# Tile 0's keys and probabilities transposed on TensorE in a fused decoder layer, with a new instruction order

### What does this kernel compute?

```python
h = rms_norm(x, norm_g[l])
proj = h @ w_in[l]
u_lru, q_gla, k_gla, v_gla, g_lr, q_xa, gate = jnp.split(proj, split_points, axis=-1)
u = causal_depthwise_conv(u_lru, conv_w[l], conv_b[l])
y_lru = rg_lru(u, lru_w_a[l], lru_b_a[l], lru_w_i[l], lru_b_i[l], lru_lambda[l])
y_gla = gla(q_gla, k_gla, v_gla, g_lr, gla_w_g2[l], gla_b_g[l], gla_norm_g[l])
mem_n = rms_norm(mem, mem_norm_g[l])
y_xa = memory_cross_attention(q_xa, mem_n, w_mem_kv[l])
y = jnp.concatenate([y_lru, y_gla, y_xa], axis=-1) * jax.nn.silu(gate)
x = x + y @ w_out[l]
...
# inside gla: the state's update contracts over the positions of a chunk of 64
kv = jnp.einsum("bnjhk,bnjhv->nbhkv", k * jnp.exp(cum_last - cum), v)
...
# inside memory_cross_attention: p (4 heads, 256 memory tokens) is contracted over the tokens
p = jax.nn.softmax(scores, axis=-1).astype(vh.dtype)
o = jnp.einsum("bhsm,bmhd->bshd", p, vh)
```

### What was edited?

For tile 0 alone, the transposing transfers `trk(0)`, `tp(0, 0)` and `tp(0, 1)` are gone from SyncE's queue. TensorE transposes the four 128x128 blocks of `KD` (`ktr`) and the eight of `P` (`ptr`, once for each half) into the PSUM bank that it also uses for the hidden state's transposes, and VectorE copies the bank to `KTM` (`kte`) or `PT` (`pte`). Later tiles keep their transfers, with their semaphores counted from tile 1. The lists of steps of all engines are ordered anew, in the head, the loop and the tail: for example SyncE's queue begins with the two halves of tile 0's input, and GpSimd issues the small loads of `CST` and `WGL` ahead of the first piece of weights. The diff, cut to its core (the lists of TensorE's head in full, of the others in part):

```diff
--- before.py
+++ after.py
@@ -155,6 +155,7 @@
         a_tap0, d_tap, p_ub, a_tr, a_ti = sem("a_tap0"), sem("d_tap"), sem("p_ub"), sem("a_tr"), sem("a_ti")
         a_ea, a_sq, a_lnm, a_exm, p_bx, d_scan, p_hst, y_lru = sem("a_ea"), sem("a_sq"), sem("a_lnm"), sem("a_exm"), sem("p_bx"), sem("d_scan"), sem("p_hst"), sem("y_lru")
         d_nx, a_enx, a_lnx, d_sp, d_cum, a_eq, a_ek, p_dec = sem("d_nx"), sem("a_enx"), sem("a_lnx"), sem("d_sp"), sem("d_cum"), sem("a_eq"), sem("a_ek"), sem("p_dec")
+        d_kte, d_pte = sem("d_kte"), sem("d_pte")
         d_qz, d_kd, s_ktm, d_atm, d_upd, p_sbf = sem("d_qz"), sem("d_kd"), sem("s_ktm"), sem("d_atm"), sem("d_upd"), sem("p_sbf")
         a_gsq, a_gln, a_grs, p_gx, y_gla = sem("a_gsq"), sem("a_gln"), sem("a_grs"), sem("p_gx"), sem("y_gla")
@@ -340,9 +341,26 @@
                     m = e.matmul(out=PB[b][:, h * 128:(h + 1) * 128], lhsT=KD[:, h // 2, j * 128:(j + 1) * 128], rhs=QZ[:, h, j * 128:(j + 1) * 128], start=True, stop=True)
                 m.then_inc(full[b], 1)
 
+            def ktr(t):
+                b = begin(("ktr", t), RT, (d_kte, t + 1))
+                e.wait_ge(d_kd, t + 1)
+                for i in range(2 * NSUB):
+                    m = e.transpose(out=PTB[:, i * 128:(i + 1) * 128], in_=KD[:, i // NSUB, (i % NSUB) * 128:(i % NSUB + 1) * 128], identity=IDN)
+                m.then_inc(full[b], 1)
+
+            def ptr(t, j):
+                b = begin(("ptr", t, j), RT, (d_pte, NSUB * t + j + 1))
+                e.wait_ge(d_nrm, NSUB * t + j + 1)
+                for i in range(8):
+                    m = e.transpose(out=PTB[:, i * 128:(i + 1) * 128], in_=P[:, i // 2, (i % 2) * 128:(i % 2 + 1) * 128], identity=IDN)
+                m.then_inc(full[b], 1)
+
             def kv(t):
                 bs = [begin(("kv", t, hf), RB, (d_upd, NCH * t + 3 + hf)) for hf in range(2)]
-                e.wait_ge(s_ktm, 16 * (t + 1))
+                if t == 0:
+                    e.wait_ge(d_kte, 1)
+                else:
+                    e.wait_ge(s_ktm, 16 * t)
                 for j in range(NSUB):
                     if first("v", t, j):
                         e.wait_ge(*released("v", t, j))
@@ -387,7 +405,10 @@
 
             def pvm(t, j):
                 b = begin(("pv", t, j), RB, (y_xa, NSUB * t + j + 1))
-                e.wait_ge(s_pt, 16 * (NSUB * t + j + 1))
+                if t == 0:
+                    e.wait_ge(d_pte, j + 1)
+                else:
+                    e.wait_ge(s_pt, 16 * (NSUB * (t - 1) + j + 1))
                 if t == 0:
                     for mc in range(2):
                         e.wait_ge(*released("mv", mc))
@@ -465,231 +486,234 @@
 
             gb(0)
             gb(1)
+            tr(0, 0)
             gb(2)
             gb(3)
-            tr(0, 0)
+            tr(0, 1)
             gb(4)
+            glr(0)
             gb(5)
-            tr(0, 1)
             u(0, 1)
-            glr(0)
             u(0, 0)
+            lo(0)
+            u(0, 2)
+            lg(0, 0)
+            u(0, 3)
+            lg(0, 1)
+            lg(0, 2)
+            u(0, 4)
+            lg(0, 3)
+            u(0, 5)
+            u(0, 6)
             tr(1, 0)
-            u(0, 2)
-            lo(0)
-            u(0, 3)
-            lg(0, 0)
-            lg(0, 1)
-            u(0, 5)
-            lg(0, 2)
-            lg(0, 3)
-            u(0, 4)
-            k(0)
+            u(0, 7)
+            g(0, 0)
+            g(0, 1)
             lg(0, 4)
             tr(1, 1)
-            u(0, 6)
+            k(0)
             lg(0, 5)
-            mtr(0)
-            g(0, 1)
-            u(0, 7)
-            g(0, 0)
-            u(1, 0)
-            xq(0, 1)
-            u(1, 1)
-            v(0, 1)
-            q(0)
-            mtr(1)
-            glr(1)
             lg(0, 6)
             v(0, 0)
+            mtr(0)
+            u(1, 0)
             g(1, 0)
+            u(1, 1)
+            q(0)
+            v(0, 1)
+            u(1, 2)
+            ktr(0)
+            xq(0, 0)
+            g(1, 1)
+            mtr(1)
+            xq(0, 1)
             lg(0, 7)
+            att(0, 0)
+            kv(0)
+            glr(1)
+            lg(1, 0)
+            lo(1)
             mv(0)
-            xq(0, 0)
-            kv(0)
-            u(1, 2)
             mk(0)
             mk(1)
+            lg(1, 1)
             mv(1)
             sc(0, 0, 0)
-            lg(1, 0)
-            g(0, 7)
-            att(0, 0)
-            g(1, 1)
+            v(1, 0)
+            o(0, 0)
             u(1, 3)
             sc(0, 0, 1)
-            v(1, 0)
-            lo(1)
-            att(0, 1)
-            o(0, 0)
-            g(0, 5)
+            g(0, 4)
+            sc(0, 1, 0)
             ones(0, 0)
             g(0, 6)
-            g(0, 4)
-            lg(1, 1)
-            sc(0, 1, 0)
+            g(0, 5)
+            g(0, 7)
+            ptr(0, 0)
+            lg(1, 2)
             xq(1, 0)
-            xq(1, 1)
+            att(0, 1)
+            k(1)
+            sc(0, 1, 1)
             g(0, 2)
             g(0, 3)
-            sc(0, 1, 1)
-            lg(1, 2)
-            k(1)
+            xq(1, 1)
             u(1, 4)
-            o(0, 1)
             u(1, 5)
-            v(1, 1)
-            outa(0, 0, 0)
-            ones(0, 1)
             pvm(0, 0)
             lg(1, 3)
+            o(0, 1)
+            v(1, 1)
+            u(1, 6)
+            ones(0, 1)
+            u(1, 7)
+            ptr(0, 1)
+            q(1)
+            lg(1, 4)
+            sc(1, 0, 0)
+            outa(0, 0, 0)
             outa(0, 0, 1)
-            u(1, 6)
-            sc(1, 0, 0)
+            lg(1, 5)
             outb(0, 0, 0)
             outb(0, 0, 1)
-            lg(1, 4)
+            pvm(0, 1)
...
@@ -843,8 +867,10 @@
                 m = NSUB * t + j
                 b, _ = slot["sc", t, j, hp]
                 e.wait_ge(d_mx, 2 * m + hp + 1)
-                if m:
-                    e.wait_ge(s_pt, 16 * m)
+                if 0 < m <= NSUB:
+                    e.wait_ge(*filled("ptr", 0, m - 1))
+                elif m:
+                    e.wait_ge(s_pt, 16 * (m - NSUB))
                 for hh in range(2):
                     i = 4 * (m % 2) + 2 * hp + hh
...
@@ -1280,8 +1306,21 @@
                 e.wait_ge(a_ek, t + 1)
                 if t:
                     e.wait_ge(*filled("att", t - 1, NSUB - 1))
-                    e.wait_ge(s_ktm, 16 * t)
+                    if t == 1:
+                        e.wait_ge(*filled("ktr", 0))
+                    else:
+                        e.wait_ge(s_ktm, 16 * (t - 1))
                 e.tensor_tensor(out=KD[:, :, :], in0=PB[b][:, :].rearrange("p (c t) -> p c t", c=2), in1=CUM[:, :, :], op=ALU.mult).then_inc(d_kd, 1)
+
+            def kte(t):
+                e.wait_ge(*filled("ktr", t))
+                e.tensor_copy(out=KTM[:, :, :], in_=PTB[:, 0:512].rearrange("p (c t) -> p c t", c=4)).then_inc(d_kte, 1)
+
+            def pte(t, j):
+                e.wait_ge(*filled("ptr", t, j))
+                if j:
+                    e.wait_ge(*filled("pv", t, j - 1))
+                e.tensor_copy(out=PT[:, :, :], in_=PTB[:, :].rearrange("p (c t) -> p c t", c=8)).then_inc(d_pte, 1)
...
@@ -1373,240 +1412,243 @@
                     a = e.tensor_scalar(out=W2[:, 8 + 2 * i + m, :], in0=W2G[:, m, :], scalar1=pv(PV_GNG + 2 * i + m), scalar2=None, op0=ALU.mult)
                 a.then_inc(d_w2g, 1)
 
+            gbc(0)
+            gbc(1)
+            xn(0, 0)
+            xn(0, 1)
+            idn()
             dcon()
             msq(0)
-            gbc(0)
+            gbc(2)
+            hte(0, 1)
+            gbc(3)
+            wgh()
+            sqa(1, 0)
+            glx(0)
+            sqa(1, 1)
+            gbc(4)
+            nx(0)
+            taps(0, 0, 1)
+            taps(0, 2)
+            gbc(5)
             msq(1)
-            gbc(1)
-            xn(0, 0)
-            wgh()
-            idn()
-            gbc(2)
-            gbc(3)
-            sqa(1, 0)
-            xn(0, 1)
-            hte(0, 1)
-            gbc(4)
-            sqa(1, 1)
...
+            mxn(1)
+            kd(0)
+            qz(0)
+            kte(0)
+            taps(1, 2)
+            vc(0, 1)
...
+            scan(0, 6)
+            mx(0, 1, 1)
+            pte(0, 0)
+            iu(1, 2)
+            nrm(0, 1)
...
             yxa(0, 0)
+            iu(1, 3)
+            pte(0, 1)
             vc(1, 1)
-            kd(1)
...
@@ -1752,127 +1794,127 @@
             e.memset(SBF[0][:, :, :], 0.0)
             e.memset(DEC[1][:, :, :], 1.0).then_inc(p_init, 1)
             e.wait_ge(p_init, 1)
-            w1l(0)
-            wgll()
-            wail()
-            w1l(1)
-            w1l(7)
             cstl()
             rs0(0)
+            wgll()
+            w1l(0)
+            rs0(1)
+            wail()
+            w1l(7)
+            w1l(1)
+            rsa(1)
+            w1l(2)
+            cast(0, 0)
```

(341 more changed lines are left out.)

568 lines of the change are left out of this document (234 added, 334 removed).

### What did one profiled run look like?

How to read it: one execution, slowest core, us unless ns; L and a number is a source line. 1 busy time by engine, 2 the same in 40 slices (tenths; PEclk the granted TensorE clock), 3 DMA queues, 4 the chain that set the end, 5 groups by cost and what they waited for, 6 DMA issues and landing times.

```text
span 923.7 us, 24636 instructions; the slowest of 8 cores (913.4 to 923.7 us)
## 1 busy us (share of the span) xinstructions
PE 873.8 (95%) x7116; PEld 621.9 (67%) x7116; DVE 710.7 (77%) x1396; ACT 779.6 (84%) x1562; POOL 417.7 (45%) x833
## 2 busy tenths in 40 slices
PE   5579979999999999999999999999999999999996
PEld 1356847667676767767677776767676776867672
DVE  4557658787878878787887878788787878787784
ACT  2578758989989898998989898898989899897993
POOL 3215426355353635436364534536363553634572
PEclk9789989999999999999999999999999999999999
DMA  9999944342334234343433234343323324333113
GB/s 202 181 185 184 195 82 115 92 91 63 101 70 98 65 86 98 71 87 70 99 92 80 78 84 87 70 107 70 98 64 88 98 70 88 69 76 103 42 36 104
DMA packets 95254, 88.61 MB, mean 96 GB/s; under 512 B 74129, under 2 KB 74641, under 8 KB 95121
## 3 DMA queue, kind: packets, MB, share of 16 engines
q1 hardware_dynamic: 87152, 71.52, 32.1%
q0 software_dynamic: 7824, 15.47, 10.8%
q10 hardware_dynamic: 146, 0.05, 0.0%
HBM read 67.88 MB, written 16.78 MB: 92 GB/s over the span
## 4 chain that ended last, share of the span: by engine, by line
PE 71%; DMA 8%; issue 7%; ACT 7%; DVE 4%; SPq 1%; POOL 1%; DVEq 0%; ACTq 0%; POOLq 0%
PE pb L273 26%; PE pb L258 11%; PE pb L421 8%; PE pb L407 8%; DMA xl<-x 6%; PE pb L289 6%; DMA PT<-P 2%; PE pb L267 2%; PE pb L396 2%; PE pb L268 1%; PE pb L385 1%; DVE P L1335 1%; PE pb L376 1%; SPq L1959 1%; ACT LA L758 1%
## 5 line engine op out<-in xcount | busy, mean ns | idle before, releaser
L273 PE MATMUL pb<-ht,W 128*128 128x256 bf16 x3072 | 359.3, 273 | 4.9 <-ACT sgl L784 3.9
L273 PEld LDWEIGHTS pb<-ht,W 128*128 128x128 bf16 x3072 | 298.2, 98 | 53.3 <-issue 8.7
L1204 DVE SCALAR_TENSOR_TENSOR LU<-pb,PV,LU 128x256 f32<-128x256 f32 x384 | 170.8, 476 | 43.6 <-ACT LU L741 29.9
L258 PE MATMUL pb<-ht,W 128*128 128x259 bf16 x1024 | 138.2, 283 | 8.8 <-DVE MGB L1366 3.4
L1686 POOL TENSOR_TENSOR LM<-LM,IU 128x256 f32<-128x256 f32 x128 | 91.5, 724 | 104.6 <-ACT LM L775 104.4
L407 PE MATMUL pb<-W,sgl 128*128 128x512 bf16 x512 | 121.6, 381 | 1.6 <-DMA W<-w 1.0
L421 PE MATMUL pb<-W,sgx 128*128 128x512 bf16 x512 | 120.5, 379 | 0.0
L258 PEld LDWEIGHTS pb<-ht,W 128*128 128x128 bf16 x1024 | 100.0, 100 | 28.6 <-issue 10.3
L1226 DVE TENSOR_TENSOR_SCAN LM<-LA,HST,LM 128x256 f32<-128x256 f32 x128 | 100.7, 797 | 3.5 <-POOL LM L1686 2.4
L1678 POOL CAST UB<-LU 128x256 bf16<-128x256 f32 x128 | 51.7, 412 | 104.9 <-DVE LU L1204 104.9
L1695 POOL TENSOR_TENSOR sgl<-sgl,LM 128x256 bf16<-128x256 bf16 x128 | 88.3, 690 | 0.8 <-ACT sgl L784 0.8
(11 more groups left out here) (137 smaller groups left out, 1486.8 us busy)
## 6 DMA issues: line engine op xcount, KB each, us to landing
xl<-x SPq DMA_DIRECT2D x64, 512.0 KB, 4.9
out<-xl SPq DMA_DIRECT2D x31, 512.0 KB, 2.9
W<-w POOLq DMA_DIRECT2D x12, 1024.0 KB, 27.7
WKV<-wkv POOLq DMA_DIRECT2D x2, 1024.0 KB, 28.1
W2G<-w SPq DMA_DIRECT2D x2, 1024.0 KB, 15.2
MX<-mem SPq DMA_DIRECT2D x2, 512.0 KB, 6.5
WAI<-wai POOLq DMA_DIRECT2D x1, 512.0 KB, 21.0
PT<-P SPq DMA_TRANSPOSE x32, 3.3
```

The lines of the kernel that those rows point to most:

```text
L258: m = e.matmul(out=PB[b][:, 0:T + 3], lhsT=W1[:, P_L + c // 4, dc, (c % 4) * 128:(c % 4 + 1) * 128], rhs=HT[t % 2][:, dc, HALO - 3:HALO + ...
L273: m = e.matmul(out=PB[b][:, off + i * T:off + (i + 1) * T], lhsT=W1[:, piece, dc, (c0 + i) * 128:(c0 + i + 1) * 128], rhs=HT[t % 2][:, dc, ...
L1204: m = e.scalar_tensor_tensor(out=LU[:, n % 4, :], in0=PB[b][:, kk:kk + T], scalar=pv(PV_CONVW + 4 * c + kk), in1=LU[:, n % 4, :], op0=ALU. ...
```

### How fast was the old version?

| what | before |
|---|---|
| time, median of 3 runs | 921.75 us (921.5 to 923.06) |
| the profiled execution | 925.27 us, span of its slowest core 923.7 us |
| busy TensorE (PE), ScalarE (ACT), VectorE (DVE), GpSimd (POOL) | 873.8, 779.6, 710.7, 417.7 us |
| PE busy in 0 to 20, 60 to 80, 80 to 100, 100 to 120 us | 11.29, 17.83, 18.80, 18.61 us |
| PE busy in 120 to 173 us | 47.39 us |
| PE busy in 700 to 800 us | 99.64 us |
| PE busy in 860 to 924 us | 55.55 us |
| DMA share in 80 to 100, 100 to 120, 120 to 173 us | 1.07, 1.08, 0.37 |

### What was expected?

The prediction took TensorE to bound the kernel, with gains left in the head and start. Its terms summed as 921.75 - 8.0 + 2.6 - 3 = 913.4 us; it predicted 913.5 us, between 905.5 and 920.5.

### Faster or slower?

New time over old: 0.983, so faster.

| what | after |
|---|---|
| time, median | 906.54 us; the kernel before, with its runs on the same chip added, 921.98 us |
| ratio to before | 0.983, 95% interval 0.9813 to 0.9847: faster by 15.4 us |
| the profiled execution | 906.44 us, span of its slowest core 904.9 us (before 925.27 and 923.7) |
| spans of the eight cores | 899.9 to 904.9 us, mean 902.6 (before 913.4 to 923.7, mean 919.3) |

The account below looks back on a forecast made before the run.

Parts of the forecast that it names:

- The stall at the first probabilities goes, minus 8.0: Head, 110 to 130 us: 6.2 us of TensorE idle time and 1.8 us of lower clock both vanish, minus 8.0 us.
- Twenty transposes cost 2.6 us: Head: 20 added TensorE transposes, at 1.02 us for eight, add 2.6 us; VectorE has room for the three copies.
- The keys' transfer is not where TensorE waits: Head: TensorE does not wait at tile 0's keys' transfer, so no gain was counted for replacing it.
- About 3 us at the start, by the early input: Start, 40 us from 20 us on: TensorE idle 17.5 us; earlier input for tile 0 gains only about 3 us.
- A new order can win almost nothing in the loop: Loop: TensorE is busy for 99.64 us from 700 to 800 us, so reordering gains almost nothing.
- The tail: 0: Tail: its steps are reordered, not shortened, so 0 us gained.
- The strongest other side: Head: weights issued later, output weights no earlier, idle time only moves, transposes add: about 925 us; 0.06 for slower.

### Why was the prediction right in direction and range, and too small in size?

**The outcome.** The kernel went from 921.98 to 906.54 us, 15.4 us faster. 913.5 was forecast, within 905.5 to 920.5, so the time lies 1.0 us inside the fast end of the range. Its main cause is the new order of all engines, in the head together with the quick transposes that it needs, and in the loop by itself. The trade of transfers for transposes alone, in the old order, gave 919.68 against 920.39 us (ratio 0.9985, 0.9965 to 1.0004), which is no clear difference. The new order without the trade gave 946.02 us. Both together gave 906.54. Of the 16.7 us by which the mean core's span fell in the profiled executions, 10.1 lie before the end of tile 2, 4.7 between the ends of tiles 2 and 13, and 1.9 after the last scan.

**"The stall at the first probabilities goes, minus 8.0" was right as a stage and somewhat too large as a price.** The forecast took 6.2 us of idle time and 1.8 us of half clock, from 110 to 130 us of the slowest core. On the mean of the cores the same count gives 5.0 and 2.2 us there before, and 0.6 and 0.0 in the new kernel, so 6.6 us went. One core's wait was read as the chip's. With the trade for the probabilities alone the old order took 918.8 us against 922.68, 3.9 us less. With 1.2 us for sixteen transposes taken off, 6.6 us would have been 5.4, so the old order gave back a part.

**"Twenty transposes cost 2.6 us" was too much.** The price, 1.02 us for eight, came from 23.5 us of the kernel before, where transposes start 107 ns apart and a record lasts 311 ns. This is the rate of the lower clock level, although the profile's clock shows 1.00 there for want of a record. Where the new transposes run they start 56 ns apart, each record is 219 ns, and eight take 0.61 us, as eight of the kernel before did at 73 us. Four for the keys take 0.38, so all twenty take 1.6 us. The Trainium skill, "TensorE: Matmul & The Clock Gate", section "PE-mode transpose", states about 275 ns for one in a kernel's context, and that the result lands in PSUM and needs a copy by VectorE; the trace agrees on the copy (0.68 us for eight blocks), and its 219 ns decides on the duration.

**"The keys' transfer is not where TensorE waits" was true of the old order and misled.** In the old order, moving the keys to TensorE made it wait 2.7 us for VectorE's copy on the slowest core, and took back about 3 of the 4 us that the probabilities gave. In the new order the same move is what lets the state's update stand early: with transfers in that order TensorE waited 14.1 us for the keys, 11.9 us behind the softmax and 9.2 us for the probabilities. A transfer that nobody waits for can still be what keeps the order as it is.

**"About 3 us at the start, by the early input" had the size and not the reason.** Up to 60 us the mean core's idle time fell from 25.8 to 23.9 us, and what half clock costs, half of TensorE's busy time at that rate, from about 14.6 to 13.3 us, together 3.2 us. But with SyncE's first eight loads put back in their old order the new kernel took 906.5 us. The input was ready 4 us later and TensorE's first transposes came 4.0 us later, and by 39 us later waits had taken in all but 1.1 us of it. Which of the other moves at the start did it was not tried.

**"A new order can win almost nothing in the loop" was the step that failed.** It rested on 99.64 us of busy TensorE in 100 on one core, from 700 to 800 us. The same core was idle for 4.1 us from 230 to 810 us, and its busy time hides late starts besides. From the end of tile 2 to the end of tile 13 the kernel before took 576.7 to 581.9 us depending on the core, and the cores with the longest stage had the longest spans; the new one takes 573.6 to 573.9 us on all. With the old head kept, and the new order from the loop's second pass on, it took 573.8 us again, which shows that the loop's order does it and not the head. The old loop took 576.9 us behind the trade alone, 576.3 behind the new head and 579.0 with the probabilities' trade alone, so by these runs the order is worth 2.5 to 5.2 us on the mean core. What went are late starts of TensorE: 8.7 to 13.1 us of them before and 5.1 to 5.3 us after, and without them every core with complete records takes 568.0 to 568.8 us in both kernels. On the slowest core before, 3.6 us of the 13.1 came in six late starts of projections behind the attention scores, and four of its waits there, 2.7 us, ended when ScalarE had emptied a bank.

**"The tail: 0" was off by 2.** From the last scan to the end it took 27.1 us before and 25.2 after. With the old head in front of the new loop and tail it took 25.2 as well, but the old tail took 25.8 us behind the trade alone and 25.7 behind the new head. So 0.5 to 0.6 us is the tail's own order; the rest of the 1.9 came without it, and its cause is open.

**The head.** TensorE's idle time up to 173 us fell by 6.0 us, and what half clock costs there by about 4.2 us, on average over the cores. Less the 1.6 us of transposes that is 8.6 of the 10.1 us; the rest was not traced, and the end of tile 2 is not the same amount of TensorE work in both orders, since later steps stand before or after it. The forecast had 8.4 us for the whole kernel and meant all of it for the head. That this is near the head's gain is partly luck: the stall was priced 1.4 us too high and the transposes 1.0 us too high, and these cancel. The shortfall is the loop, the tail, and the spread of the cores: the slowest core's span fell by more than the mean (923.7 to 904.9 against 919.3 to 902.6).

**The strongest other side**, that output weights land no earlier and the idle time only moves, did not come. In the new kernel TensorE waits for them for 1.7 us in all on the slowest core.

**What stays open.** How the head's gain divides among single moves was not tried. Neither kernel made of one order's head and the other's loop gives the loop's worth as a total, because each pays where the two meet (2.8 us of idle time in one, 6.2 in the other); only the stages behind that place do.

### What carries over to other kernels?

Removing a wait and reordering around it are not two gains to be added. Price them as a pair: here the trade alone gave 0.7 us, within the noise, the order alone lost 25.6, and both gave 15.4. Before writing off a loop that one core's profile shows 99.6% busy, compare the pace over many tiles on every core, and read TensorE's late starts and not only its idle time; the slowest core sets the time, and here it ran 8 us behind the best order without a single idle gap over 0.84 us. Take the price of an added instruction from rows that run at the rate of the place where it will stand, and see by the distance of starts which rate that is.

### What did the runs show of the hardware?

- The same program on eight cores ran the same 11 tiles in 576.7 to 581.9 us with one order and in 573.6 to 573.9 us with another, at a granted clock of 1.00 in both.
- A matmul of 256 columns has a record of 273 ns, and the next starts 109 ns after it, so short waits leave little idle time: on one core of the kernel before, late starts worth 8.7 us left 1.2 us of it in 11 tiles.
- Before the first clock record (27.7 to 43.8 us into the span) the profile's clock shows 1.00, and transposes start 107 ns apart, as where it reads 0.50; at a recorded 1.00 they start 56 ns apart.
- Small transposing transfers behind loading weights took 20.18 us (keys) and 15.54 us (probabilities) to land, at a mean DMA share of 0.98 while they were under way, against a median of 3.3 us for those of the probabilities over the whole kernel before.
- The second half of the input, issued early, was ready 4 us sooner, TensorE's first transposes started 4.0 us sooner, and the kernel took 906.5 us either way.
